# One decoder layer on Trainium2: thirteen expert steps in place of fourteen, a state store and an input transposition issued earlier

## The chip, the cores and the metric

The kernel runs on one core of one Trainium2 chip. The metric is the device time of one execution in microseconds. The kernel before took 561.65 us, the median of 3 runs (560.95 to 564.87). The profiled execution took 558.52 us, of which its span, from the first instruction to the last, is 556.7 us.

## What is computed

One inference step of a one-layer decoder: 512 prompt tokens and 64 sample tokens (8 sequences of 8), 576 in all, of width 1024, in float32. The mixer comes first (one input projection, a gated recurrence beside a four-head retention with a 128x128 state for each head, one output projection). Then each token is routed to two of 16 experts:

```
u2    = rmsnorm(x) * scale + shift
g_sel = argmax(u2 @ w_rg + b_rg)                 # one of 4 groups
top_i = top_k(u2 @ w_re + b_re inside g_sel, 2)  # two of its 4 experts
h     = silu(u2 @ w_g[e]) * (u2 @ w_u[e])        # 1024 -> 256, twice
out   = sum over the two: gate * (h @ w_d[e])    # 256 -> 1024
y     = x + g2 * rmsnorm(out)
```

The outputs are the tokens and the states after the step; `ret_sample` (8 sequences, 4 heads, 128x128 each) is 512 KB for each head. Counted with the reference on its own inputs, experts 0 to 15 receive 56, 25, 46, 49, 86, 48, 40, 62, 90, 98, 85, 37, 105, 114, 114 and 97 tokens.

## The kernel before, in words

**The order.** Up to some 333 us the mixer runs. Then the last tiles are normalised, every token is routed on VectorE (DVE), and the experts run one step after another, from 361 us to 536 us. At the end the sums of all experts are read back, normalised and stored.

**Steps.** `STEPS` (L54) lists the expert steps. The first `FIRST` = 3 steps hold experts 0, 1 and 2, whatever the routing. The other `SORTED` = 13 experts are ranked by their token counts (`places`, `orders`), the largest first. Nine ranked positions have a step of their own, of up to 128 tokens. The four smallest share two steps, (9, 10) and (11, 12): each takes half of the 128 rows, up to 64 tokens (`paired`, L162). So `NST` is 14. If more than `BIG` ranked experts have over 64 tokens, or one has over 128, `over` is set (L2358) and every engine takes the other branch of an If: 16 experts, each over all 5 token tiles, with no gathering.

**Weights.** An expert's gate, up and down matrices are three pieces of 1 MB. `place_pieces` (L167) gives each piece in order the slot that is free first: 9 slots in `ring` and, once the projections are done, 4 more in `uT`, `hy` and `outbT`. SyncE (SP) issues the loads in this order; each waits until the piece before it in its slot is used up. The pieces of the fixed steps, `early` (L474, nine of them), are loaded ahead of the routing. The rest, `late` (39), wait for `s_order` (L596), because their source address is the ranked expert's number.

**One single step** on TensorE (PE) is `expert_in` (64 matmul records 128x128, gate and up), `slot_tokens` of the step 3 ahead, and `expert_out` (8 records 128x512). **One paired step** has `pair_in` (L1330: needs all four gate and up pieces; 64 records of half width, 128x256). Its second half is put off into the next step: the next `expert_in` starts, `pair_turn` transposes in its middle, `pair_out` follows it and then the next step's own `expert_out`. `expert_in` waits for the transposed input of its own step (`s_xgTd`) and for the products of the step before (`s_hs`, `s_hm`).

**ScalarE (ACT)** takes the Silu of each step's gate half and scales the first half of the outputs. Ahead of its loop it runs `take_first` (copies half of step 0's input from PSUM) and `store_rest` (L1801): it issues the stores of head states 1, 2 and 3 and then waits until the stores of heads 0 and 1 have landed, because their source is overwritten later. The store of head 0 is issued before.

**VectorE (DVE)** at step e: `hits(e + 3)`, then the products Silu x up (L2528 for a paired step, L2532 for a single one), then `take_input(e + 1)` (a STREAM_TRANSPOSE of 128x1024, L2439, that waits for the gathered rows of step e + 1), `numbers(e + 3)`, `pick_gates` and the second half of the outputs.

**GpSimd (POOL)** has one queue: for each step it gathers the input rows (four indirect DMAs, L753), the gates of the step two back (L771), and adds the output rows of the step three back to `f_dram` (two indirect DMAs, L782). Each add waits until the add before it to the same half has landed.

Of the kernel before, what the change touches and what calls it, by code (L numbers as in the profile page):

```python
# [13 lines left out]
I32 = mybir.dt.int32  # L14
# [27 lines left out]
SLOTS = 9  # L42
# [6 lines left out]
BLK = P // PARTS  # L49
QD = D // PARTS  # L50
ABSENT = 8192.0
FIRST = 3
SORTED = NE - FIRST
STEPS = [()] * FIRST + [(0,), (1,), (9, 10), (2,), (3,), (4,), (11, 12), (5,), (6,), (7,), (8,)]  # L54
NST = len(STEPS)
BIG = sum(len(held) == 1 for held in STEPS)
HALFCAP = CAPACITY // 2
# [92 lines left out]
def paired(e):  # L150
    return len(STEPS[e]) == 2

# [29 lines left out]
def build(nc, x_prompt, x_sample, state_conv, state_lru, state_ret, c_prompt, c_sample, w_mod, b_mod,  # L182
# [6 lines left out]
    with ExitStack() as ctx:  # L189
# [281 lines left out]
            else:  # L471
                used[p] = (s_down, a + 1)
        expert_pieces = [p for p in weight_pieces() if p[0] in ("wg", "wu", "wd")]
        early, late = expert_pieces[:SLOTS], expert_pieces[SLOTS:]  # L474
        assert all(slot[p] < SLOTS for p in early)
        flat = [uT[:].rearrange("p k n -> p (k n)"), hy[:].rearrange("p m n -> p (m n)"),
                outbT[:].rearrange("p h n -> p (h n)")]
# [9 lines left out]
        def tiny(at, *dims):  # L487
            v = small[:, at:at + int(np.prod(dims))]
            return v.rearrange("p (a b) -> p a b", b=dims[1]) if len(dims) == 2 else v
# [6 lines left out]
        lastr, lastg = tiny(152, TILES), tiny(160, TILES)  # L496
        key = lem[:, 2, 0:SORTED]
        grid = tiny(192, SORTED, SORTED)
        order = tiny(368, SORTED).bitcast(I32)
        ordf = tiny(384, SORTED)  # L500

        def spread(eng, parts, done):

# [11 lines left out]
        def overflow(eng):  # L515

            eng.wait_ge(s_over, 1)
            return eng.value_load(over[0:1, 0:1], min_val=0, max_val=1) > 0
# [7 lines left out]
        def _(sp):  # L526
            chosen = {}

            def expert_of(a, b):
                if a < FIRST:  # L530
                    return slice(a, a + 1)
                at = STEPS[a][b]
                if at not in chosen:
                    chosen[at] = sp.value_load(order[0:1, at:at + 1], min_val=FIRST, max_val=NE - 1)
                return bass.ds(chosen[at], 1)
# [955 lines left out]
        def _(act):  # L1491
# [267 lines left out]
            def store_state(h, src):  # L1759
                act.dma_start(ret_sample[0, :, h].rearrange("b k e -> k b e"), src[h % 2])\  # L1760
                    .then_inc(s_ssto if h < 2 else s_u2st[h % 2], 16)
# [36 lines left out]
                    total = bank[1][:, 0:1]  # L1798
                f(ss[:, 3, t, 0:1], total, ACT.Sqrt, s_frms, scale=1.0 / D, bias=eps[:, 0:1])

            def store_rest():  # L1801
                act.wait_ge(s_sold, 2)
                store_state(1, again)
                for h in range(2, NH):
                    act.wait_ge(s_snew, 2 * (h - 1))
                    store_state(h, s0)
                act.wait_ge(s_ssto, 16 * 2)

            with act.If(overflow(act)):
                store_rest()  # L1810
                with act.Fori(0, NE) as e:
                    for t in range(TILES):
                        n = rows(t)
                        act.wait_ge(s_h1, e * TILES + t + 1)
                        f(hb[0][0:n], bank[0][0:n, 0:FE], ACT.Silu, s_h1e)
                        act.wait_ge(s_hTp, e * TILES + t + 2)
                        act.wait_ge(s_dn, e * TILES + t + 1)
                        f(hT[0].rearrange("p (k i) -> p k i", i=P)[:, :, 0:n],
                          bank[2][:, 0:FE].rearrange("p (k i) -> p k i", i=P)[:, :, 0:n],
                          ACT.Copy, s_hTe)  # L1820
                for i, t in enumerate(END_ORDER):
                    act.wait_ge(s_f, i + 1)
                    square_f(i, t, Y[:, t])
            with act.Else():
                def take_first():
                    act.wait_ge(s_xgT, 1)
                    f(xgT[0][:, 0:4, :].rearrange("p k i -> p (k i)"), bank[2][:], ACT.Copy,
                      s_xgTd)

                def take_out(e):  # L1830
                    act.wait_ge(s_down, e + 1)
                    if e >= 2:
                        act.wait_ge(s_ost[0][e % 2], 16 * (e // 2))
                    if e < FIRST:
                        act.wait_ge(s_gs[e % 2], 16 * (e // 2 + 1))
                        f(eo[e % 2][:, 0:512], bank[4], ACT.Copy, s_eoa,
                          scale=gsl[e % 2][:, e:e + 1])
                    elif e < NST - 1:
                        act.wait_ge(s_pick, e - FIRST + 1)
                        f(eo[e % 2][:, 0:512], bank[2 if paired(e) else 4], ACT.Copy, s_eoa,  # L1840
                          scale=gpick[e % 2])
                    else:
                        f(eo[e % 2][:, 0:512], bank[4], ACT.Copy, s_eoa)

                def take_turned(e):
                    act.wait_ge(s_turned, sum(paired(i) for i in range(e + 1)))
                    act.wait_ge(s_down, e - 1)
                    f(hT[e % 2], bank[3][:, FE:2 * FE], ACT.Copy, s_hTt)

                take_first()  # L1850
                store_rest()
                for e in range(NST):
                    act.wait_ge(s_in, 3 * e + (3 if paired(e) else 1))
                    if e >= 2:
                        act.wait_ge(s_hm, FT * (e - 1))
                    f(hb[e % 2], bank[2 if paired(e) else 0][:, 0:FE], ACT.Silu, s_hs)
                    if paired(e):
                        continue
                    if e and paired(e - 1):
                        take_turned(e - 1)  # L1860
                        take_out(e - 1)
                    take_out(e)
                f(softp[:, 0, 0:1], eps[:, 0:1], ACT.Sqrt, s_act)

                for i, t in enumerate(END_ORDER):
                    if t in ON_DVE:
                        act.wait_ge(s_f, i + 1)
                        square_f(i, t, Y[:, t])
                    else:
                        act.wait_ge(s_comb, i + 2)  # L1870
                        square_f(i, t, summed[t])

        @block.vector
        def _(dve):
# [552 lines left out]
            with dve.Else():  # L2427
# [90 lines left out]
                for e in range(NST):  # L2518
                    if e + AHEAD < NST:
                        hits(e + AHEAD)  # L2520
                    if e >= 2:
                        dve.wait_ge(s_down, e - 1)
                    dve.wait_ge(s_hs, e + 1)
                    for m in range(FT):
                        o = slice(m * P, (m + 1) * P)
                        if paired(e):
                            dve.wait_ge(s_in, 3 * e + 3)
                            v.tensor_tensor(out=hg[e % 2][:, o], in0=hb[e % 2][:, o],  # L2528
                                            in1=bank[3][:, o], op=ALU.mult).then_inc(s_hm, 1)
                        else:  # L2530
                            dve.wait_ge(s_in, 3 * e + m + 2)
                            v.tensor_tensor(out=hT[e % 2][:, o], in0=hb[e % 2][:, o],  # L2532
                                            in1=bank[(1, 6)[m]][:, 0:P], op=ALU.mult)\
                                .then_inc(s_hm, 1)
                    if e + 1 < NST:
                        take_input(e + 1)
                    if e + AHEAD < NST:
                        numbers(e + AHEAD)
                    if e == 2:
                        dve.wait_ge(s_gw, 2)  # L2540
                        for k in range(2):
                            dve.wait_ge(s_u2st[k], 16 * (5 - 2 * k))
                        ranks_of(STEPS[NST - 1][0], lastr)
                        link(v.tensor_tensor(out=masked, in0=gates[:, :, FIRST:NE],
                                             in1=mine.unsqueeze(1)
                                             .to_broadcast([P, TILES, SORTED]), op=ALU.mult))
                        link(v.tensor_reduce(out=lastg, in_=masked, axis=AX.X, op=ALU.add))
                        for t in range(TILES):
                            v.tensor_scalar(wlast[:, t], con[:, C_IOTA:C_IOTA + P],
                                            lastr[:, t:t + 1], lastg[:, t:t + 1],  # L2550
                                            ALU.is_equal, ALU.mult).then_inc(s_last, 1)
                    if NST - AHEAD <= e < NST - 1:
                        take_last(e + AHEAD - NST)
                    if FIRST <= e < NST - 1:
                        pick_gates(e)
                    if paired(e):
                        continue
                    if e and paired(e - 1):
                        take_out(e - 1)
                    take_out(e)  # L2560
# [49 lines left out]
```

## Time and profile before

| | |
|---|---|
| median of 3 runs | 561.65 us |
| profiled execution | 558.52 us, span 556.7 us, 1.8 us around it |
| PE busy | 521.9 us (94%) |
| DVE / ACT / POOL busy | 260.2 / 151.2 / 155.0 us |
| mean DMA rate over the span | 231 GB/s |
| chain that ended last | PE 83%, DMA 8%, DVE 5%, ACT 2% |

The chain is followed back from the last instruction; its shares say which engine each microsecond of the end hangs on. Busy shares are means over stages with different limits, so the stretches have to be read one by one. The DMA share of a stretch is the mean busy share of 16 DMA engines and can come out a little over 1.

### The profile page before, as it was taken

How to read it: one execution, taken by the hardware profiler on the slowest of the kernel's cores; microseconds unless marked ns; L12 is line 12 of the kernel's file. 1: busy time of each engine (PE TensorE's matmuls, PEld its weight loads, DVE VectorE, ACT ScalarE, POOL GpSimd, SP SyncE). 2: the span in 40 equal slices, each digit the busy share in tenths (PEclk: the TensorE clock that was granted, in tenths of full speed). 3: DMA queues.
4: the chain of work that ended last, by engine and by line, in shares of the span. 5: the costliest groups of instructions: out<-in, count | busy, mean ns of one | idle time of the engine just before them, and what ended most of it. 6: DMA issues, size and time to landing. Idle time of an engine off the chain costs nothing.

```text
span 556.7 us, 7549 instructions
## 1 busy us (share of the span) xinstructions
PE 521.9 (94%) x2798; PEld 324.2 (58%) x2798; DVE 260.2 (47%) x759; ACT 151.2 (27%) x293; POOL 155.0 (28%) x166
## 2 busy tenths in 40 slices
PE   8999999999999999999999998746999899989994
PEld 6677755544454554566444445444877668567851
DVE  3435385513123331436143665734576655563338
ACT  7332687712112231223222344200100011000132
POOL 3006000116000000003000203343677747665610
PEclk8999999999999999999999999986999899999998
DMA  9999997899500000049430039495999999999684
GB/s 291 356 335 340 338 354 316 300 387 342 205 1 0 0 0 1 1 148 396 156 114 38 20 99 379 138 410 181 289 349 335 357 389 349 356 362 359 86 207 172
DMA packets 47417, 128.85 MB, mean 231 GB/s; under 512 B 5506, under 2 KB 18210, under 8 KB 41234
## 3 DMA queue, kind: packets, MB, share of 16 engines
q1 hardware_dynamic: 30912, 99.36, 48.6%
q0 software_dynamic: 11408, 24.39, 16.9%
q10 hardware_dynamic: 5058, 4.58, 2.4%
q8 instruction: 24, 0.39, 0.3%
q14 instruction: 15, 0.12, 0.1%
HBM read 116.48 MB, written 17.30 MB: 240 GB/s over the span
## 4 chain that ended last, share of the span: by engine, by line
PE 83%; DMA 8%; DVE 5%; ACT 2%; issue 1%; SPq 0%; ACTq 0%; DVEq 0%
PE psum L810 81%; DMA out_dram<-arena 4%; DMA ring<-in_w_mod_dram 2%; PE psum L813 2%; DMA u_dram<-arena 2%; DVE arena L2374 1%; DVE x L2379 1%; ACT arena L1493 1%; DVE arena L2439 1%; DMA hy<-in_c_sample_dram 1%; ACT L1493 0%; SPq L568 0%; DVE arena L2320 0%; ACT hy L1493 0%; ACT ss L1493 0%
## 5 line engine op out<-in xcount | busy, mean ns | idle before, releaser
L810 PE MATMUL psum<-ring,uT 128*128 128x512 f32 (+1 forms) x384 | 126.5, 522 | 0.0
L810 PEld LDWEIGHTS psum<-ring,uT 128*128 128x128 f32 (+1 forms) x384 | 56.6, 173 | 60.1 <-issue 55.8
L1493 ACT ACTIVATE arena<-psum 128x512 f32<-128x512 f32 (+6 forms) x80 | 35.7, 476 | 179.7 <-PE psum L810 149.2
L810 PE MATMUL psum<-uT,ring 128*128 128x288 f32 x256 | 64.9, 410 | 0.1
L810 PE MATMUL psum<-ring,arena 128*64 128x256 f32 (+2 forms) x192 | 52.9, 504 | 11.7 <-DVE arena L2532 11.7
L810 PE MATMUL psum<-arena,ring 128*128 128x128 f32 x512 | 58.9, 275 | 4.3 <-DVE arena L2439 2.7
L810 PEld LDWEIGHTS psum<-arena,ring 128*128 128x128 f32 x512 | 58.4, 192 | 7.5 <-issue 7.5
L753 POOL DMA_INDIRECT arena<-u_dram,part_tok x52 | 53.4, 1026 | 32.6 <-DVE slot_tok L2339 18.0
L810 PEld LDWEIGHTS psum<-uT,ring 128*128 128x128 f32 x256 | 47.8, 190 | 16.3 <-issue 4.0
L782 POOL DMA_INDIRECT f_dram<-arena,add_tok x26 | 41.5, 1598 | 27.9 <-issue 11.2
L810 PEld LDWEIGHTS psum<-ring,arena 128*64 128x64 f32 (+1 forms) x192 | 23.4, 160 | 35.8 <-issue 31.3
L1493 ACT ACT_TABLE_LOAD x33 | 42.3, 1283 | 3.1 <-issue 2.1
L810 PE MATMUL psum<-arena 128*128 128x128 f32 (+6 forms) x253 | 40.7, 329 | 2.5 <-issue 1.7
L810 PEld LDWEIGHTS psum<-arena 128*128 128x128 f32 (+4 forms) x253 | 25.9, 158 | 16.5 <-issue 13.9
L699 POOL DMA_DIRECT2D out_dram<-arena x1 | 0.8, 822 | 123.8 <-DVE arena L2112 123.8
L810 PE MATMUL psum<-ring,hy 128*128 128x512 f32 (+1 forms) x80 | 32.9, 600 | 0.5 <-ACT arena L1493 0.5
L810 PE MATMUL psum<-ring,outbT 128*128 128x512 f32 (+1 forms) x80 | 32.4, 594 | 0.0
L1493 ACT ACTIVATE arena<-psum,uT 128x512 f32<-128x512 f32 x10 | 6.9, 687 | 78.8 <-DVE uT L2498 54.9
L2532 DVE TENSOR_TENSOR arena<-arena,psum 128x128 f32<-128x128 f32 x24 | 6.8, 287 | 45.7 <-PE psum L810 32.2
L2439 DVE STREAM_TRANSPOSE arena<-arena 128x1024 f32<-128x1024 f32 x13 | 26.3, 2022 | 0.0
L1493 ACT ACTIVATE arena<-psum,con 128x128 f32<-128x128 f32 x36 | 10.4, 367 | 53.1 <-PE psum L810 45.5
L2081 DVE TENSOR_TENSOR arena<-arena,con 128x512 f32<-128x512 f32 (+1 forms) x10 | 6.3, 635 | 36.6 <-ACT arena L1493 32.8
(261 smaller groups left out, 618.7 us busy)
## 6 DMA issues: line engine op xcount, KB each, us to landing
ring<-in_w_mod_dram SPq DMA_DIRECT2D x24, 1024.0 KB, 11.6
ring<-in_w_exp_down_dram SPq DMA_DIRECT2D x12, 1024.0 KB, 15.1
ring<-in_w_exp_gate_dram SPq DMA_DIRECT2D x11, 1024.0 KB, 9.0
ring<-in_w_exp_up_dram SPq DMA_DIRECT2D x11, 1024.0 KB, 12.7
ring<-in_w_in_dram SPq DMA_DIRECT2D x10, 1024.0 KB, 9.9
ring<-in_w_out_dram SPq DMA_DIRECT2D x4, 1024.0 KB, 7.4
uT<-in_w_exp_gate_dram SPq DMA_DIRECT2D x4, 1024.0 KB, 12.4
f_dram<-in_consts_dram POOLq DMA_DIRECT2D x2, 1536.0 KB, 16.6
```

What stands on the lines that cost most here:

```text
L699: pool.dma_start(ret_prompt[0, 0].rearrange("h k e -> k h e"), S.rearrange("p (h e) -> p h e", e=DK)).then_inc(s_store, 16)
L753: pool.indirect_dma_start(out=xg[e % 2][:, b * QD:(b + 1) * QD], out_offset=None, in_=u2_dram.rearrange("n (g c) -> (n g) c", g=PARTS), in ...
L782: pool.indirect_dma_start(out=f_dram[c], in_=eo[e % 2][:, c * HALF:(c + 1) * HALF], in_offset=None, compute_op=ALU.add, out_offset=bass.In ...
L810: return nc.tensor.matmul(out, lhsT, rhs, start=first, stop=last)
L813: return nc.tensor.transpose(out, src, ident[0:src.shape[0], 0:src.shape[0]])
L1493: return nc.scalar.activation(out, src, func, **kw).then_inc(done, 1)
L2081: v.tensor_tensor(out=each(dst), in0=each(src), in1=cs, op=ALU.mult)
L2374: v.scalar_tensor_tensor(out=Y[:, t, o], in0=src[:, o], scalar=ss[:, 3, t, 0:1], in1=tab["g2" + tag(t)][:, o], op0=ALU.mult, op1=ALU.mult)\
L2379: v.tensor_tensor(out=x[:, t, o], in0=x[:, t, o], in1=Y[:, t, o], op=ALU.add)\
L2439: v.transpose(xgT[e % 2].rearrange("p k (b s) -> p k b s", s=BLK), xg[e % 2].rearrange("p (b q k) -> p k b q", b=PARTS, k=KT))\
L2532: v.tensor_tensor(out=hT[e % 2][:, o], in0=hb[e % 2][:, o], in1=bank[(1, 6)[m]][:, 0:P], op=ALU.mult)\
```

## The change

- `FIRST` goes from 3 to 2. Fourteen experts are ranked. Eight ranked positions have steps of their own, and the six smallest share three steps, (8, 9), (10, 11) and (12, 13). `NST` goes from 14 to 13 and `BIG` from 9 to 8.
- `early` holds the pieces of the fixed steps, now six; 42 pieces wait for the ranking.
- The comparison grid of the ranking is 14x14 in place of 13x13, and two small buffers move to make room.
- The store of head state 1 is taken out of `store_rest` and issued on ACT before `take_first`. The rest and the wait stay behind `take_first`.
- In a paired step DVE runs `take_input(e + 1)` before it waits for the step's Silu, in place of after the products.

```diff
-FIRST = 3
+FIRST = 2
 SORTED = NE - FIRST
-STEPS = [()] * FIRST + [(0,), (1,), (9, 10), (2,), (3,), (4,), (11, 12), (5,), (6,), (7,), (8,)]
+STEPS = [()] * FIRST + [(0,), (1,), (8, 9), (2,), (3,), (10, 11), (4,), (5,), (12, 13), (6,), (7,)]
...
-        early, late = expert_pieces[:SLOTS], expert_pieces[SLOTS:]
+        early, late = expert_pieces[:3 * FIRST], expert_pieces[3 * FIRST:]
...
-        order = tiny(368, SORTED).bitcast(I32)
-        ordf = tiny(384, SORTED)
+        order = tiny(400, SORTED).bitcast(I32)
+        ordf = tiny(416, SORTED)
...
-            def store_rest():
+            def store_second():
                 act.wait_ge(s_sold, 2)
                 store_state(1, again)
+
+            def store_rest():
                 for h in range(2, NH):
...
+                store_second()
                 take_first()
                 store_rest()
...
+                    if paired(e):
+                        take_input(e + 1)
                     dve.wait_ge(s_hs, e + 1)
...
-                    if e + 1 < NST:
+                    if e + 1 < NST and not paired(e):
                         take_input(e + 1)
```

## Rows read from the trace of the kernel before

**Rows 1.** The page: PE's busy row, and the DMA share in 40 slices.

```profile
PE 521.9 (94%) x2798; PEld 324.2 (58%) x2798; DVE 260.2 (47%) x759; ACT 151.2 (27%) x293; POOL 155.0 (28%) x166
DMA  9999997899500000049430039495999999999684
```

**Rows 2.** The chain of waits in order of time: start us, us, what.

```profile
359.39 20.00 DMA out_dram<-arena
379.41 0.39 ACT arena L1493
...
380.26 56.73 PE psum L810 x380
...
486.18 0.28 DVE arena L2528
486.46 1.93 DVE arena L2439
488.39 0.20 issue
488.59 3.81 PE psum L810 x32
```

**Rows 3.** Timeline of PE, 360 to 537 us: start, length, what, idle before.

```profile
360.92 7.38 PE L810 MATMUL psum<-arena,ring 128*128 128x128 f32 x64 [1.57 <-DVE arena L2431]
...
386.10 7.31 PE L810 MATMUL psum<-arena,ring 128*128 128x128 f32 x64
...
397.01 7.31 PE L810 MATMUL psum<-arena,ring 128*128 128x128 f32 x64
...
440.10 5.19 PE L810 MATMUL psum<-arena,uT 128*128 128x128 f32 x32 [2.74 <-DVE arena L2439]
...
478.34 0.43 PE L810 MATMUL psum<-uT,arena 128*64 128x256 f32 x1
...
503.52 7.31 PE L810 MATMUL psum<-arena,ring 128*128 128x128 f32 x64
...
532.66 3.60 PE L810 MATMUL psum<-ring,arena 128*128 128x512 f32 x8
```

**Rows 4.** Timelines of ACT at 359 to 370 us and of DVE at 482 us.

```profile
359.38 0.60 ACT L1493 ACTIVATE arena<-psum 128x512 f32<-128x512 f32 x1 [7.90 <-PE psum L813]
363.19 12.00 ACTq L1760 DMA_DIRECT2D out_dram<-arena  x1
...
482.38 0.34 DVE L2494 TENSOR_SCALAR uT<-uT 128x13 f32<-128x13 f32 x1 [3.75 <-DMA arena<-gates_dram,slot_tok]
```

**Rows 5.** Stretches: us, PE busy, granted clock, DMA share, GB/s.

```profile
351.00:359.00 8.00, 6.27 (x33) 1.00 0.26 89
380.00:385.00 5.00, 4.74 (x6) 0.50 0.50 150
385.00:390.50 5.50, 5.50 (x43) 1.00 0.29 85
395.00:512.00 117.00, 111.51 (x790) 0.99 1.04 358
516.00:533.00 17.00, 17.00 (x127) 1.00 0.73 92
```

**Rows 6.** DMA queues and adds, 395 to 512 us: MB, share; median us to landing.

```profile
q1 hardware_dynamic: 5903, 33.13, 71.9%
q0 software_dynamic: 4781, 8.60, 31.4%
...
f_dram<-arena,add_tok POOLq DMA_INDIRECT x18, 10.1
```

**Rows 7.** Issues at 345.06, 368.33, 390.58, 439.79, 486.21, 492.43 us; last column us to landing.

```profile
out_dram<-arena ACTq DMA_DIRECT2D x1, 512.0 KB, 7.5
ring<-in_w_exp_down_dram SPq DMA_DIRECT2D x1, 1024.0 KB, 12.5
ring<-in_w_exp_gate_dram SPq DMA_DIRECT2D x1, 1024.0 KB, 5.9
ring<-in_w_exp_gate_dram SPq DMA_DIRECT2D x1, 1024.0 KB, 16.2
ring<-in_w_exp_gate_dram SPq DMA_DIRECT2D x1, 1024.0 KB, 12.9
ring<-in_w_exp_down_dram SPq DMA_DIRECT2D x1, 1024.0 KB, 24.3
```

More of the change, by code:

```diff
@@ L1848, in take_turned @@
                     f(hT[e % 2], bank[3][:, FE:2 * FE], ACT.Copy, s_hTt)
+                store_second()
                 take_first()
```

## The prediction

> **What bounds the kernel now.** The page comes first: PE is busy 94% of the span, and the DMA engines are full in most slices from the 27th on [rows 1]. The chain of waits then says where PE itself waits: it runs through PE but for a 20.00 us store at 359.39 and, at 486, DVE's products and a transposition ahead of PE's next start [rows 2]. PE's timeline gives the lengths. One single step takes 397.01 - 386.10 = 10.91 us. A paired step with the step behind it takes 503.52 - 478.34 = 25.18 us, idle time included. The expert stretch runs from 360.92 to the last `expert_out` at 532.66 [rows 3]. The stretches and queues show the second resource: from 395 to 512 us the DMA share is 1.04 at 358 GB/s, while between 380 and 390.5 it is 0.29 to 0.50 and after 516 the weights are in [rows 5].
>
> The reader should see in this that PE has not once waited for weights, yet the loads fell behind it: a piece issued at 390.58 lands after 5.9 us, one at 439.79 after 16.2, the last at 492.43 after 24.3 [rows 7]. Between 390.6 and 492.4 SP issues 33 pieces (the 7th to the 39th late one), so 32 land in 516.7 - 396.5 = 120.2 us, one in 3.76 us. PE uses 3 in 10.91 us, one in 3.64, and six and three in the 25.18 of a pair and its neighbour, one in 2.80. The lead of the loads pays the difference. It was built while PE stood still.
>
> **The change on PE.** All of this is counted from 360.92 to the start of the last `expert_out`.
> - Steps: 13 in place of 14. Seven single steps outside the pairs at 10.91 make 76.4. Three pairs with their neighbours follow.
> - `take_input` ahead of the products: DVE goes straight from the products to its other work, and PE need no longer wait the 1.93 us of the transposition [rows 2]. It still waits for Silu and products, about 0.8. So a pair with its neighbour is 25.18 - 1.93 = 23.25, three are 69.75. The bounds of this edit per pair are 0 (the transposition only moves ahead of the products when DVE comes late: at 482.38 it had stood 3.75 us for the gates' gather, and reached the pair's wait about a microsecond before the Silu [rows 4]) and 2.74, the whole wait [rows 3].
> - Store 1 ahead of `take_first`: it is issued near 352 and not 359.39, in a stretch where the DMA share is 0.26 [rows 5]. Store 0, issued into full engines, took 7.5 us [rows 7], so it lands by 359.5, before step 0's Silu is due at about 364.6, and the wait of 19.43 us at ACT ends before it begins. Next in line is the issue of store 3, which held ACT's queue 12.00 us with two stores ahead of it [rows 4]. With store 1 gone I take 0; the other bound is the full 12.00, ACT free at 375.2 and not 379.4. Its contention with the first gather costs 0 to 1 us. Without this stall step 0 takes 10.91, where it took 386.10 - 360.92 = 25.18: 14.3 less, 2.3 of it the low clock (0.50 granted) behind the idle time [rows 5].
> - The ranking's grid: four operations a sixth longer, under 0.3 us, hidden by PE's `state_step` and `keep_running`; at worst 0.3 on the start.
>
> If weights were always there, the last step would end at 360.92 + 76.4 + 69.75 = 507.1, where it ends at 532.66 + 3.6 = 536.3: 29.2 us less.
>
> **The change on the DMA.** Three pieces more (3.1 MB) wait for the ranking, and what was loaded at 333 us is now loaded behind 359. The demand on the engines rises just where they are full. In rows: queue q1 needs 0.719 x 117 / 33.13 = 2.54 us for a MB, 2.66 for a piece; divided by the sum of the shares, 1.033, 2.58. Queue q0, gathers and adds, needs 0.314 x 117 / 8.60 / 1.033 = 4.1 us for a MB [rows 6]. One add step less gives back 0.52 MB, 2.2 us, most of it after the last weight.
>
> Landing times from the rows of before: the 6th late piece lands at 368.33 + 12.5 = 380.8, the 7th at 396.5. That gap of 15.7 us holds 12 that no transfer filled, because PE stood and freed no slot. With the stall gone it closes. Store 1 takes another 1.5 us of work out of it (0.5 MB, between the two queues' prices). So piece n lands 13.4 us earlier than the n-th of before: the 22nd at 456.0 - 13.4 = 442.6, the 34th at 499.1 - 13.4 = 485.7. The 42nd, three more, comes at 516.7 - 13.4 + 3 x 3.76 = 514.6.
>
> Now lay PE over it. PE reaches the second pair (step 7, which needs the 22nd piece) at 360.92 + 4 x 10.91 + 23.25 + 10.91 = 438.7 and waits 3.9 us. It reaches the third (step 10, the 34th) at 442.6 + 23.25 + 10.91 = 476.8 and waits 8.9, to 485.7. From there 23.25 + 7.3 lead to the last `expert_out` at 516.3; its down matrix landed at 514.6. Idle time of 11.7 and 2.7 us was followed by 2.3 and 1.5 us of low clock (the 5.19 us where 32 records take 3.7 [rows 3]); between them I take 2.0 for the wait of 8.9. That gives 518.3 against 532.66, **14.4 us less**. The tail does not change: the adds trail by 10.1 us each [rows 6], but PE's waits give them room. I put 0 on it, 0 to 2 at the bounds.
>
> **The sum.** 558.5 - 14.4 = 544.1 for the profiled execution. The median of before stands 3.1 us above that execution, so 561.65 - 14.4 = 547.2, rounded to 547.
>
> A rule weighed: the Trainium skill, "Perfetto Trace Analysis", section "Identifying the Most-Contended Engine", holds occupancy of 16 DMA engines to be misleading and wants the rate compared instead. "DMA: Bandwidth & Descriptors", section "Specifications", gives a ceiling of 435 GB/s. By it 358 GB/s is no limit, and the change would keep the 29 us. The rate in this trace, 358 with gathers among the weights, does not show which is right; the growing times to landing speak for a full queue. By that rule the first rival is the likeliest.
>
> **The rivals.**
> - **The loads keep up** (22%). The DMA share near 1 then only says that something is always outstanding. Growing times to landing fit that too, since a slot that comes free early is asked for early. Then PE sets the end: 561.65 - 29.2 = 532.5; with half of the DVE gain lost, 535.
> - **Little comes through** (14%). Store 3's issue still holds ACT (up to 12 us, on slots that come free later), and the third pair's four pieces come later than 485.7, since PE's quicker steps put more gathers and adds into each microsecond: at 4.1 us a piece for the last 20, 7 us more. Together 553 to 558. Against it: the first is hidden behind the wait at the second pair by 3.9 us.
> - **Slower than before** (3%). The mechanism is the same queue, its place the third pair: the start of step 10 has to fall 20.0 us behind the forecast before the time passes 567. That is the 34th piece at 505.7, or (505.7 - 364.4) / 33 = 4.28 us for each piece in place of 3.76, which gives 567 and more. The second price needed is a q0 that costs half as much again.
> - **The change does not do what it says** (2%). By the reference's counts exactly 8 ranked experts have over 64 tokens, and `BIG` is 8: nothing is left over. The smallest of the eight has 85 tokens and the largest other one 62, so a rounding of the logits would have to move three tokens. If it did, the other branch runs 16 x 5 tiles of at least 7.3 + 3.6 us (16 products of half the width and 4 of the full width of `expert_out`'s, which takes 3.6 for four [rows 3]): 870 us in place of 175, near 1250.
>
> **How the numbers follow.** The forecast has 59% and its own range of 539 to 555: the 34th piece 8 us earlier or later. The range of 8 in 10 takes in the first rival at its lower edge and a part of the second: 532 to 556. A difference of 1% (5.6 us) is about what a measurement of this kernel can tell from none. Faster by over 1%, under 556, is the forecast nearly whole (57%), the first rival (22%) and half of the second (7%): 0.86. Within 1%: the rest of these, 0.09. Slower: 0.05.
>
> **What would show it.** In the profile after: no idle time of PE between 361 and 404 and ACT's first Silu near 364.6 (store 1); the wait ahead of the step behind a pair near 0.8 us (`take_input`); 13 steps. The forecast's own mark is idle time of PE ahead of `pair_in` of steps 7 and 10, ended by a DMA into a weight slot, of about 4 and 9 us, with the DMA share near 1 from 362 to 515. If PE starts step 10 near 473 with no such wait, the first rival holds. If the 12.00 us issue is still there and the share dips behind 370, it is the second.

## The result, and the profile after

The changed kernel takes 557.4 us (median of 15 runs, 554.6 to 560.15) against 560.94 us for the kernel before (15 runs). The ratio is 0.9932, with a 95% interval of 0.9906 to 0.9958: 3.8 us faster by the ratio, where 14.4 us were forecast and a range that ended at 556. The profiled execution took 557.4 us, its span is 555.4. All ratios leave out executions over 1.5% above the fastest of the same kernel, which takes out two of the six of run e3 and none of any other.

The page after, PE's row and the DMA share; they answer to [rows 1]:

```profile
PE 516.9 (93%) x2731; PEld 314.4 (57%) x2731; DVE 255.5 (46%) x750; ACT 150.5 (27%) x292; POOL 147.3 (27%) x159
DMA  9999997899600000029530036499997999999684
```

PE is busy 5 us less, and the span fell by 1.3: what the missing step and the vanished stall give has gone into other waits and into matmuls at a lower clock. PE's timeline of the changed kernel, expert stretch (start, length, what, idle before), names them; it answers to [rows 3]:

```profile
362.46 7.38 PE L810 MATMUL psum<-arena,ring 128*128 128x128 f32 x64 [1.65 <-DVE arena L2435]
...
383.87 1.25 PE L810 MATMUL psum<-arena 128*128 128x128 f16 x5 [3.12 <-DVE arena L2318]
385.12 5.97 PE L810 MATMUL psum<-ring,arena 128*128 128x512 f32 x8
...
417.46 1.08 PE L810 MATMUL psum<-arena 128*128 128x128 f16 x5 [8.31 <-DVE arena L2324]
418.47 6.36 PE L810 MATMUL psum<-hy,arena 128*128 128x512 f32 x8
...
432.98 3.81 PE L810 MATMUL psum<-arena,ring 128*128 128x128 f32 x32 [0.71 <-DVE arena L2534]
...
470.34 5.44 PE L810 MATMUL psum<-arena,ring 128*128 128x128 f32 x32 [2.14 <-DVE arena L2534]
...
507.35 3.81 PE L810 MATMUL psum<-arena,ring 128*128 128x128 f32 x32 [1.73 <-DVE arena L2534]
...
529.34 3.60 PE L810 MATMUL psum<-ring,arena 128*128 128x512 f32 x8
```

Not one of them was ended by a weight load. The two at 384 and 417 end with the `hits` (which token sits in which row of a step) that PE's `slot_tokens` reads. DVE was late with them. Its timeline (first two rows) and ACT's (the others) say what it stood for; they answer to [rows 4]:

```profile
381.09 0.75 DVE L2453 TENSOR_SCALAR arena<-psum,arena 128x512 f32<-128x512 f32 x1 [7.25 <-DMA arena<-gates_dram,slot_tok]
412.39 0.17 DVE L2303 TENSOR_SCALAR uT<-uT 128x14 f32<-128x14 f32 x1 [10.15 <-DMA out_dram<-arena]
```

```profile
363.54 1.57 ACTq L1760 DMA_DIRECT2D out_dram<-arena  x2
366.37 0.38 ACT L1493 ACTIVATE arena<-psum 128x256 f32<-128x256 f32 x1 [4.92 <-PE psum L810]
```

The issues of stores 1, 2 and 3 (at 353.2, 363.5 and 364.7 us) and of the last weight piece (494.7 us), last column us to landing; they answer to [rows 7]:

```profile
out_dram<-arena ACTq DMA_DIRECT2D x1, 512.0 KB, 3.9
out_dram<-arena ACTq DMA_DIRECT2D x1, 512.0 KB, 24.8
out_dram<-arena ACTq DMA_DIRECT2D x1, 512.0 KB, 47.5
ring<-in_w_exp_down_dram SPq DMA_DIRECT2D x1, 1024.0 KB, 25.7
```

Store 1 lands before it matters, the 12.00 us issue of [rows 4] is gone and ACT's Silu comes at 366.37: that part did what it says. But at step 2 DVE waits for stores 2 and 3 as well, before it writes `wlast` (a table of the last step's gates) over their source. With ACT's stall gone, DVE gets there at 402.2 us, and store 3, issued beside seven weight pieces, lands at 412.3. Before the change it landed at 383.7, and DVE came to the same wait at 408.3.

The packets of the two queues, q1 with SP's weights and q10 with ACT's stores, say why it is so late. The columns are packets, MB and share. The kernel before, 364 to 376 us and then 378 to 382:

```profile
q1 hardware_dynamic: 738, 4.32, 86.3%
q10 hardware_dynamic: 790, 0.40, 11.1%
...
q10 hardware_dynamic: 1904, 0.96, 79.5%
q1 hardware_dynamic: 126, 0.45, 27.6%
```

The changed kernel, 368 to 406 us:

```profile
q1 hardware_dynamic: 1932, 10.43, 68.6%
q10 hardware_dynamic: 1938, 0.98, 8.7%
```

A store packet carries some 0.5 KB, so a store of 512 KB has about a thousand. While weights are under way, the stores advance by about one packet for each weight packet, which carries 5 to 6 KB: 790 beside 738, 1938 beside 1932. In the kernel before PE stood, freed no slots, the last weight pieces under way landed at 377.4 and 380.8, and 1904 store packets, nearly two whole stores, went through in 4 us. The stall had made the lull in which stores 2 and 3 landed. The changed kernel has no such lull. That one queue's packets hold up the other's is my reading of these counts.

The stretches of the changed kernel (us, PE busy, granted clock, DMA share, GB/s) answer to [rows 5]:

```profile
412.00:418.00 6.00, 0.54 (x4) 0.64 1.02 414
418.00:432.00 14.00, 13.89 (x77) 0.79 0.74 216
395.00:512.00 117.00, 102.96 (x711) 0.94 1.00 351
```

During and behind the long wait the granted clock is 0.64 and 0.79, and then the DMA share falls to 0.74: SP issues no piece between 409.6 and 432.6 us, since PE freed no slot. The weights, too, lose by PE's wait. The 42nd late piece lands at 520.4, against 514.6 in the forecast.

From PE's row starts, against the 10.91 and 23.25 us of the forecast: step 1 takes 17.5 us (6.6 too many), step 3 22.9 (12.0), the pair at step 7 with its neighbour 28.1 (4.8), the other two 23.2 and 24.4 (1.0 together). That is 24.4 us, and 529.34 - 362.46 = 166.9 is 24.3 more than the 142.6 that PE alone needs. Behind the last `expert_out` the span has 26.1 us where it had 24.0: the last add lands 3.9 us behind that start, where it was 1.4. Step 0 starts 1.5 us later than before. The starts of all runs lie between 360.9 and 364.6 with no order by edit, and what moves them is open.

### The profile page after: what moved, and what is told of

Read it like the earlier page. It is cut to its first block, busy times and chain, and to the rows that moved or that the text cites. A ratio compares the mean times of both kernels' runs of the same rounds, so it can differ in the third digit from the quotient of the medians.

```text
span 555.4 us, 7389 instructions
## 1 busy us (share of the span) xinstructions
PE 516.9 (93%) x2731; PEld 314.4 (57%) x2731; DVE 255.5 (46%) x750; ACT 150.5 (27%) x292; POOL 147.3 (27%) x159
## 4 chain that ended last, share of the span: by engine, by line
PE 67%; DMA 17%; DVE 8%; issue 5%; POOL 1%; ACT 1%; ACTq 0%; SPq 0%; POOLq 0%; DVEq 0%
PE psum L810 64%; DMA out_dram<-arena 9%; DMA f_dram<-arena,add_tok 3%; PE psum L813 3%; DMA arena<-gates_dram,slot_tok 3%; DMA con<-in_consts_dram 1%; DVE arena L2378 1%; DVE x L2383 1%; DMA arena<-f_dram 1%; POOL f_dram L782 1%; POOL arena L753 1%; ACT arena L1493 1%; DVE arena L2178 0%; DVE arena L2443 0%; DVE arena L2324 0%
## 5 line engine op out<-in xcount | busy, mean ns | idle before, releaser
L810 PE MATMUL psum<-ring,arena 128*64 128x256 f32 (+2 forms) x248 | 63.6, 483 | 0.0
L810 PE MATMUL psum<-arena 128*128 128x128 f32 (+6 forms) x248 | 42.1, 334 | 16.9 <-DVE arena L2324 9.8
L753 POOL DMA_INDIRECT arena<-u_dram,part_tok x48 | 49.6, 1034 | 25.6 <-issue 12.8
L810 PE MATMUL psum<-arena,ring 128*128 128x128 f32 x384 | 46.3, 282 | 6.2 <-DVE arena L2534 4.6
L810 PEld LDWEIGHTS psum<-arena,ring 128*128 128x128 f32 x384 | 45.4, 198 | 7.8 <-issue 7.8
L782 POOL DMA_INDIRECT f_dram<-arena,add_tok x24 | 38.4, 1599 | 40.9 <-issue 17.9
L810 PEld LDWEIGHTS psum<-ring,arena 128*64 128x64 f32 (+1 forms) x248 | 28.8, 154 | 25.2 <-issue 19.6
L810 PEld LDWEIGHTS psum<-arena,uT 128*128 128x128 f32 x256 | 29.2, 192 | 1.9 <-issue 1.9
L810 PE MATMUL psum<-arena,uT 128*128 128x128 f32 x256 | 29.2, 275 | 0.0
L2443 DVE STREAM_TRANSPOSE arena<-arena 128x1024 f32<-128x1024 f32 x12 | 24.3, 2028 | 0.0
```

Of the source, the lines that this page charges most:

```text
L753: pool.indirect_dma_start(out=xg[e % 2][:, b * QD:(b + 1) * QD], out_offset=None, in_=u2_dram.rearrange("n (g c) -> (n g) c", g=PARTS), in ...
L782: pool.indirect_dma_start(out=f_dram[c], in_=eo[e % 2][:, c * HALF:(c + 1) * HALF], in_offset=None, compute_op=ALU.add, out_offset=bass.In ...
L810: return nc.tensor.matmul(out, lhsT, rhs, start=first, stop=last)
L2443: v.transpose(xgT[e % 2].rearrange("p k (b s) -> p k b s", s=BLK), xg[e % 2].rearrange("p (b q k) -> p k b q", b=PARTS, k=KT))\
```

## The experiments

All ratios are against the kernel before on the same chip, with their 95% intervals; a difference of two ratios is given in per cent of the kernel before. "Mended" means a kernel with the `wlast` block later and the hits ahead of the gates' wait, the gates gathered first too where the text says so.

| run | what | ratio |
|---|---|---|
| e3 | before + store 1 early | 0.9783 (0.974 to 0.983) |
| e4 | before + 13 steps | 1.008 (1.005 to 1.011) |
| e10 | store early + 13 steps | 1.0022 (1.000 to 1.004) |
| changed | store early + 13 steps + input early | 0.9932 (0.991 to 0.996) |
| e1 | changed + `wlast` block later | 0.9871 (0.984 to 0.990) |
| e2 | e1 + hits ahead of the gates' wait | 0.9882 (0.985 to 0.992) |
| e9 | e2 + gates gathered first | 0.9872 (0.984 to 0.990) |
| e5 | 14 steps, store early, `wlast` later, hits ahead | 0.9758 (0.973 to 0.979) |
| e6 | e5 + input early | 0.9708 (0.968 to 0.974) |
| e7 | e6 + gates gathered first | 0.9642 (0.962 to 0.967) |
| e8 | e2, half of each late weight piece | 0.9484 (0.946 to 0.951) |
| e12 | e7, half of each late weight piece | 0.9632 (0.961 to 0.966) |
| e11 | e9, pairs at steps 5, 8, 11 | 0.9936 (0.992 to 0.996) |
| e13 | e9 with 9 early pieces | 0.9762 (0.973 to 0.980) |
| e14 | e7 with 6 early pieces | 0.9845 (0.981 to 0.988) |
| e15 | changed with 9 early pieces | 0.9774 (0.974 to 0.981) |

**e1: is it DVE's wait for the stores?**

```diff
-                    if e == 2:
+                    if e == 5:
                         dve.wait_ge(s_gw, 2)
```

> The changed kernel, with the block that makes wlast (and in front of it the wait for the stores of heads 2 and 3) moved from DVE's step 2 to its step 5. Theory L (the landing of small transfers holds DVE, and DVE's hits hold PE): PE's idle 8.3 us and the low clock behind it at 409 to 425 us go, the whole falls by 8 to 12 us against the changed kernel, to a ratio of about 0.975 to before, and the stall at 381 us ahead of slot_tokens stays. Theory W (the weights' landing sets the pace, as in the prediction): PE reaches the first paired step some 10 us earlier and waits there or at the next one for a weight slot; the whole falls by under 3 us.

It measured 0.9871, 0.6% under the changed kernel, 3.4 us. L had 8 to 12 us, W under 3. The 8.31 us are gone, as L says, and behind the third pair, at step 11, a weight slot is waited for, as W says, 6.20 us. The waits on small transfers stood in front of the weights', and with the first gone most of the gain goes to the second.

**e2: the hits in front of the gates' wait.**

```diff
-                    if e + AHEAD < NST:
-                        hits(e + AHEAD)
...
                         numbers(e + AHEAD)
+                    if e + 1 + AHEAD < NST:
+                        hits(e + 1 + AHEAD)
```

> As e1, and DVE runs hits(e + 4) at step e right behind numbers(e + 3), ahead of pick_gates and its half of the outputs, in place of at the top of step e + 1. Theory L: the gathers of the gates no longer stand ahead of slot_tokens, the 3.1 us at 381 us and the 0.8 us at 466 us go with the clock loss behind them, 4 to 7 us less than e1, ratio about 0.965. Theory W: no more than 1 us from e1.

No gain against e1, as W expects. PE's timeline of e2 shows where it went:

```profile
381.06 3.67 PE L810 MATMUL psum<-ring,arena 128*128 128x512 f32 x8 [0.81 <-DVE arena L2537]
...
444.78 0.83 PE L810 MATMUL psum<-ring,arena 128*64 128x256 f32 x5 [2.73 <-issue]
...
459.34 5.72 PE L810 MATMUL psum<-arena,ring 128*128 128x128 f32 x32 [7.04 <-DMA ring<-in_w_exp_up_dram]
...
501.01 5.38 PE L810 MATMUL psum<-arena,ring 128*128 128x128 f32 x32 [6.11 <-DMA ring<-in_w_exp_up_dram]
...
524.57 3.60 PE L810 MATMUL psum<-ring,arena 128*128 128x512 f32 x8
```

The stall at 384 is 0.81 us. In its place stand 7.04 and 6.11 us for the up matrices of steps 8 and 11, the single steps behind the pairs, and each is followed by a half `expert_in` of 5.4 to 5.7 us in place of 3.7. The 2.73 us lie inside `pair_in` of step 7. The profile names no releaser for them, but the 22nd piece, which `pair_in` needs, was issued at 416.7 and landed 27.8 us later, at 444.5.

**e3: the store alone.**

```diff
+                store_second()
                 take_first()
                 store_rest()
```

> The kernel before with only the store of head 1 moved ahead of take_first. Theory L: ACT's 19.4 us wait goes, the stores of heads 2 and 3 still land by 385 to 400 us, and DVE's wait at step 2 takes the place of part of it: 4 to 10 us less than before, ratio 0.982 to 0.993. Theory W: all of the 14 us come through as the weights still have slack of 16 us in the kernel before: ratio 0.975.

0.9783, 12 us, where all three edits together give 3.8. This ratio is the least certain of the table: the four executions behind it run from 548.3 to 556.4 us, and the median of all six, 554.3, would give 7.5 us. The interval of 0.974 to 0.983 takes in W's 0.975 and the edge of L's bracket. The profiled execution is the one of 556.4 us. In it step 0 takes 11.0 us, as forecast, but DVE's wait on store 3 is there (5.45 us of PE at 409), as L says: step 1 takes 12.9 and step 3 18.7, and the last `expert_out` starts only 2.1 us earlier than before. What the executions near 549 us did differently no trace shows.

**e4: the 13 steps alone.** The diff is that of `FIRST`, `STEPS`, `early` and the two buffers.

> The kernel before with only the 13 steps (FIRST 2, six late experts paired, 42 late weight pieces). Both theories: ACT's 19.4 us wait stays. Theory L: the store of head 1 now lands among 7 weight pieces in place of 4 and takes over 25 us, so ACT's wait grows by 5 to 15 us and eats what the missing step (10.9 us) gives: ratio 0.99 to 1.01. Theory W: the store takes about 20 us as before, one step goes and half of it is lost to weights: ratio 0.985 to 0.99.

1.008, slower, and inside L's bracket. My price for it was wrong: store 1 landed after 12.9 us and not over 25, and PE's first stall shrank to 4.5 us. Store 3, issued as third beside seven pieces, took 51.9 us, and PE stood for it through DVE:

```profile
421.99 1.08 PE L810 MATMUL psum<-arena 128*128 128x128 f16 x5 [12.01 <-DVE arena L2320]
```

**e5, e6, e7: 14 steps with everything else mended.** e5 is e3 with the edits of e1 (to step 4) and e2. e6 adds the change's third part. e7 turns POOL's order round:

```diff
+                    if 3 <= e < NST + 1:
+                        gather_gates(e - 2)
                     if 0 < e < NST:
                         gather_input(e)
...
-                    if 2 <= e < NST + 1:
-                        gather_gates(e - 2)
+                    if e == 2:
+                        gather_gates(0)
```

> The kernel before (14 steps, products ahead of take_input) with the store of head 1 early, the wlast block with its wait for the stores moved from DVE's step 2 to step 4, and hits(e + 4) at the end of step e, as in e2. Theory L: against e3 the 5.5 us at 409 us and the 1.3 us at 380 us go, ratio 0.960 to 0.967; 14 steps demand one weight piece in 3.1 us where 13 demand one in less, so no wait for a weight slot over 2 us. Theory W2 (with the small waits gone the weights bind, whichever the number of steps): PE waits 5 us or more for a slot in the second half and the ratio stays at 0.972 to 0.978.

> e5 and take_input(e + 1) ahead of the Silu wait in paired steps. By the prediction 1.9 us for each of two pairs: 3.9 us less than e5 (0.7%). Rival: DVE comes late behind the gates' gather, the transposition then stands ahead of the products and PE starts 0 to 1 us sooner: within 1 us of e5. If the weights bind in e5, no difference either.

> e6 and POOL gathers the gates of step e - 2 ahead of the input rows of step e (from e = 3) in place of behind them. Theory L: the gates land 4 to 5 us sooner, DVE reaches each step's waits earlier, up to 3 us less than e6. Rival: the weights or the adds bind, within 1 us of e6.

e5: 0.9758. The two stalls went, but the bracket of L (0.960 to 0.967) was missed; no weight slot is waited for, and what is left is the 2.75 us at each pair. e6: 0.5% less, 2.8 us for two pairs, between prediction and rival. At the second pair DVE came late behind the gates, and PE waited 2.57 us. e7: 0.7% less again, a little over the 3 us expected; 542.06 us in the median, the fastest that computes the whole. PE is then nearly never idle; from its timeline:

```profile
426.59 3.81 PE L812 MATMUL psum<-arena,uT 128*128 128x128 f32 x32 [0.83 <-DVE arena L2535]
...
472.32 2.92 PE L812 MATMUL psum<-arena,ring 128*128 128x128 f32 x24 [1.37 <-DMA outbT<-in_w_exp_up_dram]
...
516.39 3.60 PE L812 MATMUL psum<-ring,arena 128*128 128x512 f32 x8
```

**e8 and e12: half of the weights' bytes,** for 13 and 14 steps. The slots keep their old second halves; all the rest runs.

```diff
+                if p in late:
+                    dst, src = ((dst[:, :, 0:SLOT // 2], src[:, :, 0:SLOT // 2]) if kind != "wd"
+                                else (dst[:, 0:1], src[:, 0:1]))
                 sp.dma_start(dst, src).then_inc(landed[slot[p]], 16)
```

> e2 (13 steps) with only half of the bytes of each late weight piece loaded, 0.5 MB in place of 1; the other half of each slot keeps what was there. Theory W2: the waits of 7.0 and 6.1 us for weight slots at 452 and 495 us and those for gathers in a full queue go; PE reaches the last expert_out near 506 to 509 and the ratio falls from 0.988 to 0.955 to 0.962. Theory L alone (waits on POOL's order and not on the engines' load): the small landings stay late and less than 5 us come, ratio 0.98.

> e7 (14 steps) with half of the bytes of each late weight piece, as e8 is to e2. Theory W2: 14 steps are bound by PE, so it gives under 3 us against e7, ratio 0.959 to 0.964, and 13 steps with half of the bytes (e8, 0.948) are 7 to 9 us faster than it: the missing step's price shows only here. Rival (the load of the engines costs 14 steps as much as 13): 10 us or more less than e7.

This is the clearest pair. 14 steps gain 0.1% by it: PE bounds them. 13 steps gain 4.0%, more than W2 expected, and only there is the missing step worth something: e8 is 8 us faster than e12. With half of the bytes the small transfers land sooner too (store 3 at 383.4), so e8 by itself does not part them from the weights; that the weights are waited for is read from e2's rows above. PE's last `expert_out` in e8, and the stretch (us, PE busy, clock, DMA share, GB/s) of e8 and of e2:

```profile
504.13 3.60 PE L813 MATMUL psum<-ring,arena 128*128 128x512 f32 x8
```

```profile
395.00:512.00 117.00, 114.02 (x793) 1.00 0.83 212
```

```profile
395.00:512.00 117.00, 99.25 (x704) 0.94 1.03 363
```

And of e7, 14 steps, for comparison:

```profile
395.00:512.00 117.00, 114.81 (x814) 1.00 1.03 346
```

**e9 and e10: 13 steps mended, and without the third part.** e9 is e2 with e7's order on POOL. e10 is the changed kernel with `take_input` where it was.

> 13 steps with all that e7 has with 14: store early, take_input early, wlast block at step 5, hits at the end of a step, gates gathered first. Theory W2 (once the small waits are gone, 13 steps are bound by the weights' landing and 14 are not): the waits for slots ahead of or inside the steps behind the pairs stay at 6 to 8 us each, last expert_out near 522 to 525, ratio 0.982 to 0.988, so 10 us slower than e7. Rival (13 steps were only held by the gates): ratio 0.945 to 0.955, 8 to 11 us faster than e7.

> The changed kernel with take_input back behind the products (store early and 13 steps alone). By the prediction's price of 1.93 us for each of three pairs it is 5.8 us slower than the changed kernel, ratio 1.003. Theory L: DVE arrives late at two of the three pairs, behind the gates, and the waits ahead of pairs were 0.7, 2.1 and 1.7 us in place of 2.75: 2 to 4 us slower, ratio 0.997 to 1.000.

e9: 0.9872, in W2's bracket: what gave 14 steps 4 us gives 13 steps nothing measurable. PE waits at 414, 442, 455 and 497 us, 14.5 us together; three of these waits end with a weight load, the one of 3.87 us at 442 has no releaser in the profile and stands where e2's 2.73 stands. e10: 1.0022, 0.9% over the changed kernel, 5 us, near the prediction's 5.8 and more than L's 2 to 4. PE's waits ahead of the steps behind the pairs are 2.75, 2.23 and 2.54 us in e10 and 0.71, 2.14 and 1.73 in the changed kernel, 2.9 us less together.

**e11: the pairs later in the order.**

```diff
-STEPS = [()] * FIRST + [(0,), (1,), (8, 9), (2,), (3,), (10, 11), (4,), (5,), (12, 13), (6,), (7,)]
+STEPS = [()] * FIRST + [(0,), (1,), (2,), (8, 9), (3,), (4,), (10, 11), (5,), (6,), (12, 13), (7,)]
```

> e9 with the paired steps later in the order, at steps 5, 8 and 11 of 0 to 12 in place of 4, 7 and 10. The same weights land in the same order of time, the last near 513; what changes is how much PE work is left behind each piece. Theory W2: PE waits for the weights less in the middle and has less to do behind them, last expert_out near 517 to 520, 4 to 7 us less than e9, ratio 0.973 to 0.980. Rival (PE's waits come from the pairs' own exchange with DVE): within 1 us of e9.

Wrong: 0.9936, slower than e9. PE still waits 5.33 and 4.65 us for weights, the last `expert_out` starts at 525.82, and the third pair's outputs now reach POOL one step from the end: PE stands for the last adds.

```profile
538.54 1.12 PE L812 MATMUL psum<-arena 128*64 128x512 f32 x2 [5.39 <-DVE arena L2582]
```

**e13, e14, e15: the three pieces behind the ranking.** In e13 and e15 step 2's weights are loaded early from expert 2; e14 holds back those of the third fixed step.

```diff
-        early, late = expert_pieces[:3 * FIRST], expert_pieces[3 * FIRST:]
+        early, late = expert_pieces[:SLOTS], expert_pieces[SLOTS:]
...
-                if a < FIRST:
+                if a < 3:
                     return slice(a, a + 1)
```

> e9 (13 steps, all waits mended) with the three weight pieces of step 2 loaded ahead of the routing again, as the kernel before does with its third fixed step: 9 early pieces and 39 late ones. Their source is then expert 2 and not the ranked one, so step 2 computes with another expert's weights; the work and the bytes are the same. Theory W3 (the 13 steps are slow because three more pieces come behind the ranking, 3.7 us each in full engines): every later piece lands 8 to 11 us sooner, the waits for slots shrink to under 2 us, last expert_out near 508 to 513, ratio 0.955 to 0.966. Rival W4 (it is the density of the paired steps, six pieces in 11.6 us three times, whatever was loaded early): the waits at the third pair stay at 3 us or more, ratio 0.975 to 0.985.

> e7 (14 steps, all waits mended) with the three pieces of the third fixed step held back behind the ranking: 6 early pieces and 42 late ones, everything else as in e7. Theory W3: landing falls 8 to 11 us behind, PE waits for slots 5 to 10 us in all, 4 to 10 us slower than e7, ratio 0.972 to 0.982. Rival W4: 14 steps have room for it, within 2 us of e7.

> The changed kernel, unmended, with the three pieces of step 2 loaded early as in e13 (step 2 computes with expert 2's weights). Theory L: four pieces and not seven are issued beside the stores of heads 2 and 3, which land near 404 as in e3 and not at 412; DVE's wait at step 2 falls from 10 to under 4 us and the stalls on the gates stay: 6 to 9 us less than the changed kernel, ratio 0.977 to 0.983. If the missing step's whole worth were lost to these three pieces, ratio 0.963.

With e7 and e9, e13 and e14 make a square. Three more late pieces cost 14 steps 2.0% (e14 over e7) and 13 steps 1.1% (e9 over e13). The step less, three pairs for two, costs 1.2% where 9 pieces are early (e13 over e7) and nothing measurable where 6 are (e9 and e14 overlap). So both W3 and W4 are half right: e14 came out on W3's side and beyond its bracket (11 us over e7, where 4 to 10 were expected), e13 as W4 says. Three pieces loaded late and a third pair each cost something of their own. In e13 PE waits at the third pair and its neighbour, in e14 at its second:

```profile
494.24 6.05 PE L812 MATMUL psum<-arena,ring 128*128 128x128 f32 x32 [6.63 <-DMA ring<-in_w_exp_up_dram]
```

```profile
480.63 5.20 PE L812 MATMUL psum<-arena,ring 128*128 128x128 f32 x32 [5.92 <-DMA outbT<-in_w_exp_up_dram]
```

e15 is 1.6% under the changed kernel, 8.9 us, in L's bracket: store 3 landed after 33.6 us and the wait at step 3 is gone. More than half of the 14.4 us forecast was lost to three megabytes.

## Why the prediction was wrong

Forecast was 547.2 us, measured 557.4: the sign right, a fourth of the size. The step that failed is the laying of PE over the loads. It let PE run from 360.92 to the second pair at 438.7 with no wait on DVE beyond the 0.8 us at a pair, and then put 14.8 us of waits on weights and low clock behind it. The profile shows the reverse: 18.6 us too many at steps 1 and 3, where DVE was late behind a gates' gather and the stores and the clock fell behind the waits, 4.8 at the second pair, and no wait on weights at all. In the profiled execution the stretch came out at 166.9 us and not 157.4; its start came 1.5 us later and its tail took 2.1 more, 13.1 us in all. The time lies in the second rival's bracket, 553 to 558, but not by its terms: the 12 us issue is gone, and the third pair's last piece, though 4.4 us later than forecast at 490.1, was not waited for.

- **The steps, failed.** "13 in place of 14" was to bring PE 10.91 us less a part. PE needs what I said: with the bytes halved the last `expert_out` starts at 504.13 (e8), and the sum 360.92 + 76.4 + 69.75 less 3.6 gives 503.5. But the 13 steps, with the three pieces that go late with them, cost time in every comparison at full bytes: 0.8% alone (e4), 2.4% on top of the early store (e10 over e3; some 1.6% if e3 is taken by the median of all its executions), and 2.4% with all small waits mended (e9 over e7). The last is the firmest, about 13 us; the square of e7, e9, e13 and e14 puts it down to the three late pieces and the third pair. This is the term that sank the sum.
- **Store 1, right, with the wrong sequel.** I asked what was late next and looked at ACT's queue alone, at the 12.00 us issue, which never came. Next was another engine's wait on the same queue: DVE's for stores 2 and 3 (8.31 us of PE, and the clock). The wait was in the code, met for free in the trace of before: the stores landed by 383.7, in the lull that PE's stall made, and DVE came to it at 408.3. I should have listed every wait that the stall had covered.
- **The gates, missed.** [Rows 4] showed DVE standing 3.75 us for a gates' gather, and I used it only to bound the third edit. It was the sign of a chain (POOL's order, a gather of 6 to 10 us, DVE in order, `hits`, PE) that had no slack once PE moved up: 3.12 us at 384, and late `take_input` and products at the second and third pair.
- **The weights, right in kind, absent in the changed kernel, and in part read at the wrong steps.** In e2 the 22nd piece lands at 444.5 (442.6 forecast), the 34th at 485.4 (485.7) and the 42nd, issued at 485.8, 27.7 us later at 513.5 (514.6). The landings were priced well. PE's wait of 2.73 us inside the second pair is the 3.9 of the forecast, but at the third there was none of the 8.9. I tested only the pairs' starts. PE waited 7.04 and 6.11 us one step later, for the 26th and the 38th piece, which the single steps need right behind a pair; with the other waits that put the last `expert_out` at 524.57 and not 518.3. In the changed kernel itself DVE's waits come first and hide this one.
- **The third part, near in size, in part by luck.** 1.93 us a pair were forecast, 5.8 in all; e10 shows 5. But only the first pair's wait fell to the forecast's 0.8; at the other two DVE came late, and the waits themselves account for 2.9 of the 5 us. In the 14-step kernel it is 1.4 a pair.
- **The tail, failed by 2.1 us.** I put it at 0 with a bound of 2; the adds of the last pair come late. It is the order of the steps and not the load of the engines: with half of the bytes the tail is 26.4 us for 13 steps (e8) and 24.0 for 14 (e12).
- **The rival that the loads keep up.** At 363 GB/s and a share of 1.03 PE waits for weights (e2), and with the bytes halved, at 0.83, it never does (e8). But at a share of 1.04 it had no such wait before the change [rows 5], and in e7 one of 1.37 us at 1.03. The share near 1 does not tell a kernel that waits from one that doesn't, and the rate, 346 to 363 GB/s, hardly does. What tells is when each piece lands against when PE needs it. The Trainium skill, "Perfetto Trace Analysis", section "Identifying the Most-Contended Engine", calls the occupancy of the 16 DMA engines misleading; these traces agree. The ceiling of 435 GB/s (the Trainium skill, "DMA: Bandwidth & Descriptors", section "Specifications") was not reached in any stretch shown; the highest is 414. The first rival, the loads keep up, is true of 14 steps (e12) and false of 13.

The share of each part, in order: store 1 -2.2%, 13 steps on top of it +2.4%, input on top of both -0.9%. The first two hang on e3 and its spread. The parts don't add up one by one (the steps alone are +0.8%), which fits that they share the same full engines.

What stays open: the pace of one store packet for each weight packet is read from the counts of two kernels, and no run changed the size of a store's packets to test it. The wait for the stores was moved (e1), but a kernel that needs no such wait wasn't tried.

## What to carry to other kernels

A stall hides other waits for free, and it can be what ends them, by leaving the transfer engines idle. Before pricing its removal, list for every engine what it waits for during and shortly after the stall, and when that lands with the stall gone. Where the transfer engines are full, count the bytes that an edit moves behind the point from which they are full: here three megabytes that had been loaded in an idle stretch cost 6 to 11 us (e9 over e13, e14 over e7), where a whole step of PE takes 10.9. When demand comes in bursts, check supply at every step behind the burst, not only at its head.

## What was not expected of the hardware

A store of 512 KB took 3.9 us in a stretch with free engines (issued at 353.2) and 47.5 us beside seven weight loads and another store, twelve times as long, while a weight piece of twice the size took at most 29 us in the same kernel. Beside four pieces issued at once the second of two such stores took 40.9 us (e3), and 51.9 us as the third of three beside seven (e4). Behind PE's 7.04 us of idle time in e2 the granted clock was 0.65, and a half `expert_in` took 5.72 us in place of 3.74. Behind 0.7 to 1.9 us of idle time it took 3.81 in every run shown here. With a little more, the same idle time gave both: before the change 2.74 us were followed by 5.19 us at a clock of 0.72, and 2.75 us by 3.81 at 1.00, so the length of the wait alone doesn't fix its price.
